# Scan of tiles 5 to 7 done in the experts' turns, from streamed weights, with a ring of nine gather buffers instead of eleven

**Trace summary.** One profiled execution on the slowest core, in us unless ns is written; L12 is line 12 of the kernel. 1 busy time (PEld: TensorE's weight loads), 2 busy tenths in 40 slices (PEclk: granted clock), 3 DMA queues, 4 the chain that ended last, 5 costly groups with the idle time before them and its releaser, 6 DMA issues.

```text
span 4252.1 us, 50503 instructions
## 1 busy us (share of the span) xinstructions
PE 3207.1 (75%) x15870; PEld 1488.1 (35%) x15870; DVE 2491.0 (59%) x5512; ACT 1244.3 (29%) x3879; POOL 1365.3 (32%) x1230
## 2 busy tenths in 40 slices
PE   8999689897779866687867688876877667566665
PEld 4556354553435322233413233421333222122211
DVE  2333456655135677775457776544687854558774
ACT  2333233331013433322422322422233322223331
POOL 0000133330013444433434433343344333434442
PEclk9997799997889988899978889988999879878877
DMA  6100100005479999999999999999999999999997
GB/s 215 36 30 15 60 15 20 15 15 204 180 285 417 418 419 417 418 410 415 411 414 419 396 418 399 419 417 411 418 398 418 412 418 411 414 417 390 419 414 287
DMA packets 234162, 1331.04 MB, mean 313 GB/s; under 512 B 28482, under 2 KB 44775, under 8 KB 100378
## 3 DMA queue, kind: packets, MB, share of 16 engines
q0 software_dynamic: 148608, 1082.20, 61.7%
q1 hardware_dynamic: 84170, 246.02, 15.4%
q10 hardware_dynamic: 1152, 0.00, 0.0%
HBM read 1299.16 MB, written 31.14 MB: 313 GB/s over the span
## 4 chain that ended last, share of the span: by engine, by line
DMA 38%; PE 15%; DVE 11%; issue 4%; ACT 3%; DVEq 1%; ACTq 1%; POOL 0%; SPq 0%; POOLq 0%
DMA ex_ring<-in_expert_uv,ex_idx 35%; PE psum L2581 7%; DVE ex_ring L3046 6%; PE psum L2664 3%; PE psum L2683 2%; ACT ex_diag L2821 1%; PE psum L2557 1%; PE psum L2731 1%; DMA ex_chunk<-in_w_out 1%; ACT ex_weight L2816 1%; DMA pair_p<-scratch_mixed 1%; ACT ex_dots L2812 1%; DMA ex_ring<-in_expert_uv,ex_idxT 0%; ACTq L2817 0%; DVEq L3049 0%
## 5 line engine op out<-in xcount | busy, mean ns | idle before, releaser
L2581 PE MATMUL psum<-ex_ring,ex_diag 64*64 64x512 f32 x8192 | 1256.1, 738 | 788.1 <-ACT ex_diag L2821 751.0
L3046 DVE CUSTOM_DVE_ANT_0 ex_ring<-ex_ring,ex_x_rows 128x1024 f32<-128x1024 f32 x1024 | 1250.6, 1226 | 871.1 <-DMA ex_ring<-in_expert_uv,ex_idx 781.6
L2502 POOL DMA_INDIRECT ex_ring<-in_expert_uv,ex_idx x1024 | 1152.0, 1125 | 1839.0 <-PE psum L2581 1590.3
L2581 PEld LDWEIGHTS psum<-ex_ring,ex_diag 64*64 64x64 f32 x8192 | 303.6, 153 | 1491.6 <-ACT ex_diag L2821 1028.0
L2812 ACT ACTIVATE ex_dots<-ex_dots 128x2 f32<-128x2 f32 x512 | 104.1, 203 | 1894.2 <-DVEq L3049 1893.7
L2821 ACT ACTIVATE ex_diag<-ex_unit,ex_weight 128x64 f32<-128x64 f32 x1024 | 300.5, 340 | 38.6 <-PE psum L2581 3.1
L1145 PE MATMUL psum<-w_zx,ssd_hT 128*128 128x512 f32 (+1 forms) x768 | 295.4, 541 | 18.1 <-DMA ssd_hT<-scratch_hT 17.4
L2557 PE MATMUL psum<-ex_xT,ex_chunk 128*128 128x256 f32 (+2 forms) x1280 | 287.6, 372 | 8.0 <-DMA ex_chunk<-in_route_wq 6.7
L2557 PEld LDWEIGHTS psum<-ex_xT,ex_chunk 128*128 128x128 f32 x1280 | 219.9, 208 | 182.8 <-issue 156.5
L2816 ACT ACTIVATE ex_weight<-ex_gates,ex_dots 128x1 f32<-128x1 f32 x1024 | 246.2, 287 | 36.2 <-issue 1.0
L2664 PE MATMUL psum<-ex_chunk,pair_turned_rows 128*128 128x512 f32 (+1 forms) x512 | 246.1, 617 | 9.1 <-DMA ex_chunk<-in_w_out 8.9
(11 more groups left out here) (440 smaller groups left out, 3491.5 us busy)
## 6 DMA issues: line engine op xcount, KB each, us to landing
ex_chunk<-in_route_wq SPq DMA_DIRECT2D x80, 512.0 KB
ex_chunk<-in_w_out SPq DMA_DIRECT2D x64, 512.0 KB
ex_ring<-in_expert_uv,ex_idx POOLq DMA_INDIRECT x1024, 22.1
ex_chunk<-in_read_wq SPq DMA_DIRECT2D x32, 512.0 KB
ex_chunk<-in_w_mo SPq DMA_DIRECT2D x32, 512.0 KB
w_zx<-in_w_in SPq DMA_DIRECT2D x1, 10304.0 KB, 34.4
w_out<-in_w_out SPq DMA_DIRECT2D x2, 4096.0 KB
ex_chunk<-in_cache_mem_k SPq DMA_DIRECT2D x16, 512.0 KB
```

Of the source, the lines that this page charges most:

```text
L2502: nc.gpsimd.indirect_dma_start(out=ring[:, n % RING, :], out_offset=None, in_=io["expert_uv"], in_offset=bass.IndirectOffsetOnAxis(ap=idx[ ...
L2581: ins = nc.tensor.matmul(psum[r][c * HP:(c + 1) * HP, :], diag[half, q % 3, s, :], ring[half, n % RING, D + c * BANK:D + (c + 1) * BANK], ...
L3046: nc.vector.tensor_tensor_reduce(ring[:, n % RING, 0:D], ring[:, n % RING, 0:D], x_rows[:, tile % 3, :], 1.0, 0.0, ALU.mult, ALU.add, dots ...
```

**Starting point.**

| what | value |
|---|---|
| time, median of three runs (lowest, highest) | 4252.51 us (4251.95, 4259.95) |
| profiled execution: its time, its span | 4253.91 us, 4252.1 us |
| granted TensorE clock, mean | 0.869 of full speed |
| busy: PE, DVE, ACT, POOL | 75%, 59%, 29%, 32% |
| bytes moved, mean rate over the span | 1331.04 MB, 313 GB/s |
| of them by the indirect gathers (queue q0) | 1082.20 MB |
| chain that ended last, its largest share | gathers into ex_ring, 35% |

**Computes.**

```python
h = rmsnorm(x, norm_mix_w)
q, k, v, z, xbc, dt_raw = split_in(h @ w_in)
o_att = sink_attention(...)                              # 16 heads x 64, window 128
xs, dt, bs, cs = ssd_inputs(causal_dwconv(xpad(xbc)), dt_raw, dt_bias)  # conv of 4 taps, SiLU, softplus
y, ssm_state = ssd_chunked(xs, dt, A, bs, cs)            # chunks of 128 tokens, state carried in order
y = y + d_skip * xs
x += concat(rmsnorm(o_att), rmsnorm(y * silu(z))) @ w_out
x += memory_attention(rmsnorm(x))                        # 4 heads into 256 tokens
x += peer_ffn(rmsnorm(x))                                # per token: sum over 128 experts e of
                                                         # gate[e] * gelu(u[e] . x) * v[e]
return rmsnorm(x), swa k and v, ssm_state, conv tail, memory k and v, ...
```

**Modification.** The scan stage stops after tile 4 and stores its state. For tiles 5 to 7 the expert stage projects x, B, C and then dt and z again from `hT`, with weights streamed as 20 blocks of 128 columns (and one for dt) through the chunk buffers. The blocks come out with channels on the partitions and 384 tokens in the free dimension; they are convolved and activated there, stored to `late_cv` and `late_gates`, and loaded back per tile into the buffers of `read` (`turned_rows`, `p`, `x1`). Each tile's scan is laid over 24 turns, from turns 190, 208 and 296. The groups of `read` and of the routing get other turns, `RING` falls from 11 to 9, and VectorE's `total` of a tile now stands before `read` in its turn.

```diff
+FRONT = 5
 # ssd_prompt, each engine, and the stage's end
-            with pe.Fori(0, TILES - 1) as t:
+            with pe.Fori(0, FRONT - 1) as t:
                 turn(t, t + 1)
-            turn(TILES - 1, None)
+            turn(FRONT - 1, None)
+            sp.dma_start(io["state"], state[:]).then_inc(state_out, 16)
 # expert_mix
-    RING = 11
+    RING = 9
-    READ_AT = {4: 273}
-    DENSE_AT = {1: -19, 2: 96, 3: 208}
-    PLACE_AT = {0: -21, 1: 43, 2: 158, 3: 269, 4: 419}
-    ROUTE_AT = {0: -17, 1: 47, 2: 167, 3: 295, 4: 423}
+    DENSE_AT = {1: -19, 2: 96, 3: 229}
+    PLACE_AT = {0: -21, 1: 43, 2: 158, 3: 291, 4: 423}
+    ROUTE_AT = {0: -17, 1: 47, 2: 167, 3: 297, 4: 427}
+    TABLES_AT, HT_AT = 8, 40
+    BLOCK_AT = [47 + 4 * i for i in range(CB)]
+    DT_AT, TAIL_AT, SUMS_AT = 162, 163, 176
+    GATE_AT = [164 + 3 * j for j in range(DB)]
+    SCAN_AT = (190, 208, 296)
-        return DENSE_AT[group] + (r + 6) * 61 // 112 if group in DENSE_AT else READ_AT[group] + r
+        if group in DENSE_AT:
+            return DENSE_AT[group] + (r + 6) * 61 // 112
+        return 316 + (r + 6) // 2 if r < KEYS_AT else 277 + r
+        uses += [(at, 2, 0, ("zx", n)) for n, at in enumerate(BLOCK_AT + [DT_AT] + GATE_AT)]
 # TensorE
+            def project_block(i, half):
...
+                for b in range(4 * half, 4 * half + 4):
+                    ins = nc.tensor.matmul(psum[2 + i % 4][:, 0:HISTORY + LN], w[:, b, :], zx_hT[:, b, :], ...)
+            def project_gate(j, a):
...
+                for b in range(DB):
+                    ins = nc.tensor.matmul(psum[bank][:, a * P:(a + 1) * P], zx_hT[:, b, HISTORY + a * P:HISTORY + (a + 1) * P], w[:, b, :], ...)
+            def scan_lane(turn):
+                for i, at in enumerate(BLOCK_AT):
+                    if turn in (at, at + 2):
+                        project_block(i, (turn - at) // 2)
...
+                for j, at in enumerate(GATE_AT):
+                    if at <= turn < at + LATE:
+                        project_gate(j, turn - at)
+                for i, s in scans_at(turn):
+                    scan_step(i, s)      # transposes, C.B, decays, values, state, at 8 of 24 turns
 # VectorE
+                for i, at in enumerate(BLOCK_AT):
+                    if turn == at + 4:
...
+                        nc.vector.tensor_scalar(out, src[:, 0:LN], shared["conv"][:, 0, i:i + 1], None, ALU.mult)
+                        nc.vector.tensor_copy(raw[:, :, i], src[:, LN:LN + HISTORY])
+                        for k in range(1, CONV):
+                            dve.drain()
+                            nc.vector.scalar_tensor_tensor(out, src[:, k:k + LN], shared["conv"][:, k, i:i + 1], out, ALU.mult, ALU.add)
 # ScalarE
+                    if turn == at + 5:
+                        nc.scalar.activation(zx_rows[:, i % 2, :], zx_rows[:, i % 2, :], ACT.Silu, bias=...)
 # SyncE
+                    if turn == at + 7:
+                        sp.dma_start(io["late_cv"].rearrange("(a p) n -> p a n", p=P)[:, :, i * P:(i + 1) * P],
+                                     zx_rows[:, i % 2, :].rearrange("p (a t) -> p a t", a=LATE)).then_inc(zx_stored[i % 2], 16)
 # VectorE's turn
-                for g, r in reads.get(turn, ()):
-                    read(g, r)
                 tile, t = turn // TILE_TURNS, turn % TILE_TURNS
                 if turn >= TILE_TURNS and t == 1:
                     total(tile - 1)
+                for g, r in reads.get(turn, ()):
+                    read(g, r)
+                scan_lane(turn)
```

More of the change, by code:

```diff
@@ L1388, in _ @@
             turn(None, 0)
-            with act.Fori(0, TILES - 1) as t:
+            with act.Fori(0, FRONT - 1) as t:
                 turn(t, t + 1)
-            turn(TILES - 1, None)
+            turn(FRONT - 1, None)
         @block.gpsimd
@@ L1427, in _ @@
             turn(None, 0)
-            with pool.Fori(0, TILES - 1) as t:
+            with pool.Fori(0, FRONT - 1) as t:
                 turn(t, t + 1)
-            turn(TILES - 1, None)
+            turn(FRONT - 1, None)
         @block.vector
@@ L1616, in _ @@
             turn(0, 1, first=True)
-            with dve.Fori(1, TILES - 1) as t:
+            with dve.Fori(1, FRONT - 1) as t:
                 turn(t, t + 1)
[L1619 to L1623, removed]
+            turn(FRONT - 1, None)
+            scaled(FRONT - 1)
 def memory_kv_and_sample_step(nc, io, psum, shared, mkT, mv, w_out, w_mo, mixed_rows, w_out_in, rows_in):
@@ L2308, in expert_mix @@
         own_peak, own_total = sb("own_peak", [DEC * MEM_HEADS, 1]), sb("own_total", [DEC * MEM_HEADS, 1])
+        zx_hT, zx_rows = sb("zx_hT", [P, DB, HISTORY + LN]), sb("zx_rows", [P, 2, LN])
+        zx_flat, zx_line = zx_hT[:].rearrange("p b t -> p (b t)"), zx_rows[:].rearrange("p s t -> p (s t)")[:, 0:HISTORY + LN]
+        state, ssm_rows = zx_flat[:, 0:D], zx_flat[:, D:2 * D]
+        raw = sb("zx_raw", [P, HISTORY, CB])
+        tri, one = sb("scan_tri", [P, P]), sb("scan_one", [P, 1])
@@ new lines, in expert_mix @@
+        xdt, xend = p_flat[:, 0:D], p_flat[:, D:2 * D]
+        dec, y = x1_flat[:, 0:D].rearrange("p (s j n) -> p s j n", s=2, j=4), x1_flat[:, D:2 * D]
+        zx_in, scan_tables, zx_hT_ready, zx_chunks, zx_taken, zx_ready = (
+            sem("zx_" + n) for n in ("in", "tables", "hT_ready", "chunks", "taken", "ready"))
+        zx_stored, gate_stored = [sem(f"zx_stored{i}") for i in range(2)], [sem(f"zx_gate_stored{i}") for i in range(2)]
+        tail_full, tail_ready, tail_stored = (sem("zx_tail_" + n) for n in ("full", "ready", "stored"))
@@ new lines, in expert_mix @@
+        dec_ready, masked, scanned, gated, yms_ready, ymean_ready, yroot_ready = (
+            sem("scan_" + n) for n in ("dec_ready", "masked", "scanned", "gated", "yms_ready", "ymean_ready", "yroot_ready"))
+        y_ready, y_stored, state_ready, ssm_turned, ssm_copied, ssm_stored = (
+            sem("scan_" + n) for n in ("y_ready", "y_stored", "state_ready", "ssm_turned", "ssm_copied", "ssm_stored"))
+        fills = Fills(sem, "scan", [
+            ("xs0", 2), ("xs1", 3), ("bc", 4), ("yo0", 5), ("yo1", 2), ("G0", 3), ("G1", 4), ("yd0", 5), ("G2", 2),
+            ("G3", 3), ("yd1", 4), ("st0", 5), ("st1", 2)])
@@ L2310, in expert_mix, with by_head, per_head, scans_at @@
+        def by_head(ap):
+            return ap.rearrange("p (h d) -> p h d", d=HD)
+        def per_head(ap, n=NH):
+            return ap[:, :, None].broadcast_to([P, n, HD])
+        def scans_at(turn):
+            return [(i, turn - at) for i, at in enumerate(SCAN_AT) if 0 <= turn - at < 24]
         x_in, res_in = sem("ex_x_in"), sem("ex_res_in")
@@ L2400, in load_mixed @@
                     sp.wait_ge(ms2_ready, 2 * m)
+                    if g >= 3:
+                        sp.wait_ge(yms_ready, g - 1)
+                        sp.wait_ge(state_ready, g - 1)
+                if c and FRONT <= tile < TILES:
+                    sp.wait_ge(y_stored, 16 * (tile - FRONT + 1))
                 sp.dma_start(rows[0:n, a, :], io["mixed"][tile * P:tile * P + n, c * D:(c + 1) * D]).then_inc(mixed_in[a], 16)
@@ L2419, in load_wide, with load_scan @@
                 sp.dma_start(wide_rows[b], io["xn"][SEQ + b:SEQ + b + 1, :].broadcast_to([P, D])).then_inc(wide_in[b], 16)
+            def load_scan(i):
+                for slot in range(2):
+                    sp.wait_ge(zx_stored[slot], 16 * CB // 2)
+                if i == 1:
+                    sp.wait_ge(cv_used, i)
+                else:
+                    sp.wait_ge(read_chunks, (2 if i == 0 else 3) * READ_CHUNKS)
+                sp.dma_start(cv.rearrange("p b t -> p (b t)"), io["late_cv"][i * P:(i + 1) * P, :]).then_inc(cv_in, 16)
@@ L2438, in _ @@
                         load_keys(2 * head + i)
+                scan_moves(turn)
                 for g, r in reads.get(turn, ()):
@@ L2510, in _ @@
                         read_root(group, mean2, rstd2, mean2_ready, rstd2_ready)
+                for i, at in enumerate(SCAN_AT):
+                    if turn == at + 23:
+                        pool.wait_ge(ymean_ready, i + 1)
+                        nc.gpsimd.tensor_tensor(yroot[:], ymean[:], minus_half[:, 0:1], ALU.pow).then_inc(yroot_ready, 1)
                 if tile and turn % TILE_TURNS == 18:
@@ new lines, in project_dt @@
+            def project_dt():
+                n = chunk_of["zx", CB]
+                w = chunk[:, n % CHUNKS, 0:DB * NH].rearrange("p (b n) -> p b n", b=DB)
+                pe.wait_ge(chunk_in[n % CHUNKS], 16 * (n // CHUNKS + 1))
+                pe.wait_ge(xT_ready, 5)
+                for a in range(LATE):
+                    for b in range(DB):
+                        ins = nc.tensor.matmul(psum[2][:, a * NH:(a + 1) * NH], zx_hT[:, b, HISTORY + a * P:HISTORY + (a + 1) * P], w[:, b, :],
+                                               start=(b == 0), stop=(b == DB - 1))
+                ins.then_inc(zx_chunks, 1)
@@ new lines, in turn_tail @@
```

(224 more changed lines are left out.)

224 lines of the change are left out of this document (209 added, 15 removed).

**Predicted.** The prediction took the scan stage as not limited by transfers and the expert stage as bound by its bytes at 413 GB/s: 4252 - 182 + 54 + 10 + 25 = 4159, say 4160 us; range 4115 to 4215.

**After the run.** Change in run time: -2.4%.

The changed kernel takes 4152.09 us in the median of four runs (4147.66 to 4161.5), beside 4255.26 us for the kernel before (4251.95 to 4259.95). The ratio is 0.976, with a 95% interval of 0.9737 to 0.9782: 103 us, or 2.4%, faster. The profiled execution took 4161.5 us, with a span of 4159.7 us.

What follows compares the result with a forecast made beforehand.

Steps and rivals of the forecast that it cites:

- three tiles at 60.7 us each are 182 us, all on the path: Scan stage: five tiles instead of eight remove three tiles' loads, 182 us, since stages follow each other with a barrier.
- the expert stage lasts as long as its bytes, and 22.5 MB more cost 54 us, with 10 us for pieces of 512 bytes: Expert stage, DMA share 1.01: 22.5 MB added at 413 GB/s cost 54 us, plus 10 us for blocks in 512-byte pieces.
- the ring of nine is the doubt; I give this 25 us: Gather ring in the expert stage: nine slots keep five to six gathers in flight, running dry only at times; 25 us.
- Its engines have room: Expert stage: of 2,988 us TensorE is busy 2,171 and VectorE 1,934; the moved scan work leaves both under 80%.
- The rival: Expert stage: gathers starve every turn, 0.27 us more in 512 turns, 138 us beyond traffic, ending at 4272 us; slower 0.05.

**Why the prediction was right.**

The forecast was 4160 us, between 4115 and 4215; measured were 4152.09 us. The main cause of the gain is that the scan stage, in which transfers use 0.06 of the DMA engines, does five tiles instead of eight: in the trace the expert stage begins 185.6 us earlier. With the scan of tiles 5 to 7 (the late scan) left out altogether, the kernel took 4087.93 us beside 4260.66 before, 173 us less; the whole change, by its ratio of 0.976, takes 4158 us on that chip. So the late scan gives 70 us back in the expert stage, and 103 us remain.

- The step "three tiles at 60.7 us each are 182 us, all on the path" held: from the scan stage's first load to the first gather it is 181.5 us less.
- The step "the expert stage lasts as long as its bytes, and 22.5 MB more cost 54 us, with 10 us for pieces of 512 bytes" held in kind and nearly in size: 64 us, where the late scan cost 70 in all. The trace counts 23 MB more, whose packets take 66 us of the 16 engines. 23.07 MB of loads that nothing reads, put into the kernel before with nine buffers, cost 55 us.
- The step "the ring of nine is the doubt; I give this 25 us" named a cause that costs nothing. With nine buffers and nothing else the kernel before took 4261.2 us beside 4260.66, ratio 1.0004. Gathers land sooner, 16.6 us after their issue in the changed kernel without the late scan and 15.6 in the whole, instead of 22.1. At a gather every 2.9 us that fits two slots whose gathers merely stood in line. The changed kernel with eleven buffers was not run, so whether two more would help it is not shown.
- "Its engines have room" is true as a mean and fails in places. VectorE is busy 2,018 of the stage's 3,086 us. But turns 64 to 96, where the convolution of the new blocks meets the routing, take 198 us, and 177 without the late scan. With the large transfers left out and the arithmetic kept they still take 198 us, and with three of the four convolution taps left out as well 182. There VectorE no longer waits for gathers, which had led the chain of waits with 51.7%. Turns 192 to 224 are alike: 192 us with the large transfers as without them, 177 without the late scan.
- The terms do not simply add. Loads of 23 MB alone cost 55 us; the arithmetic with its small transfers cost 45 us (4133.08 beside 4087.93); together they cost 70. The large transfers' packets are 47 us of engine time, but leaving them out saved only about 25, since in the turns that VectorE paces the bytes pass beside it for nothing. In the changed kernel the transfers fill the DMA engines there as well (share 0.99), so that neither limit alone owns those turns.
- The rival, gathers that starve in every turn until the time is 4272 us, did not come about: over the expert stage the DMA share is 1.00.

That the sum came within 8 us is in part luck. It let 89 us be given back, 64 by bytes and 25 by the ring. The runs show some 83: 70 by the late scan, and about 13 that are gone already without it, for which the ring is not the reason.

The Trainium skill's page "Perfetto Trace Analysis", section "Optimization Strategy", says that a kernel can have regimes with different most-contended engines, and that interleaving the regimes may help. This case agrees: of the 185.6 us by which the expert stage begins earlier, 103 are kept.

One thing stays open: those 13 us. Without the late scan the gathers took 2980.8 us from first to last, beside 2970.0 in the kernel before with nine buffers, and the packets of the gathers, the same in number and size, 2637 beside 2627 us of the 16 engines. The changed turns of `read` and of the routing, or VectorE's earlier `total`, may be the reason; but the difference is within the spread of single executions, and no run isolates it.

**What to carry to other kernels.**

Work moved from a stage that moves few bytes into one bound by transfers is paid for in the bytes that it adds, and these can be priced beforehand: bytes over the stage's own rate (23 MB at 413 GB/s are 56 us; as loads alone they cost 55). Look at the busy time of the in-order engines in the very turns in which the work is put, not over the stage: without the large transfers, 32 turns in which VectorE set the pace took 198 us, where they take 177 us without the late scan. A DMA share of 0.99 does not rule this out. Buffers in a ring beyond those that keep the queue busy may be worth nothing, as eleven against nine were in the kernel before; the time from issue to landing hints at how many merely stand in line.

**What the hardware showed that was not expected.**

The core sustained 413 GB/s over 2,988 us in the kernel before, and 55 us for 23.07 MB of added loads are 418 GB/s. The Trainium skill's page "DMA: Bandwidth & Descriptors", section "Where 436 GB/s comes from", gives two limits, about 358 GB/s for transfers from HBM to SBUF and 435 GB/s for the fabric, and says that the first one binds. Here, with the program on one core, the measured rate lies well above the first and under the second, near the 425 GB/s that the same section names as measured.

Packets of 512 bytes took 28 ns in the records of the changed kernel, of 4 KB 163 ns and of 8 KB 319 ns, so a byte in a 512-byte packet took 1.4 times as long as in one of 8 KB.

A packet's time is not a matter of its size alone. In turns 64 to 96 of the kernel with the late scan's arithmetic and without its large transfers, where the DMA share fell to 0.94, an 8 KB packet of the gathers took 333 ns in the mean; with three of the four taps left out and the share at 1.00 it took 319. So a sum of packet times, and with it the DMA share, may hold time in which the engines were short of work; that this is the reason is not shown.
